# HGRN outputs computed transposed, score products alternating between the two chunk halves, and the head norm through a matrix of means, in a two-layer token mixer with experts

### What is the reference?

```python
def chunk_recurrence(q, k, v, log_f, s0):          # chunks of 64 tokens
    def step(s, xs):
        qc, kc, vc, gc = xs
        b = jnp.cumsum(gc, axis=2)
        b_last = b[:, :, -1:, :]
        o_inter = jnp.einsum('bhtd,bhde->bhte', qc * jnp.exp(b), s)
        diff = b[:, :, :, None, :] - b[:, :, None, :, :]
        rel = jnp.where(mask, jnp.exp(jnp.minimum(diff, 0.0)), 0.0)
        scores = jnp.einsum('bhtd,bhsd,bhtsd->bhts', qc, kc, rel)
        o = o_inter + jnp.einsum('bhts,bhse->bhte', scores, vc)
        s_new = s * jnp.exp(b_last[:, :, 0, :])[..., None] + jnp.einsum('bhsd,bhse->bhde', kc * jnp.exp(b_last - b), vc)
        return s_new, o
...
    o_hg = o_hg * lax.rsqrt(jnp.mean(o_hg * o_hg, axis=-1, keepdims=True) + EPS)
    o_hg = merge_heads(o_hg) * hg_norm_w.astype(jnp.float32) * jax.nn.silu(hg.astype(jnp.float32))
    y_hg = o_hg.astype(h.dtype) @ w_o_hgrn
```

### Which lines change?

Four things move together.
- The output products are transposed: values and state are the stationary operands (128 columns), scores and queries are streamed (64 columns instead of 128). The result has the value dimension on the partitions and lies in `o_two`: 64 columns at the end of bank 6 and 64 at the start of bank 7. Both products by scores come first, then both by the state, behind one wait for both states of the half. The transposed keys move to bank 5, and PE no longer waits for `S` before it transposes them.
- The level products alternate between the two chunks (`j` is now the inner loop).
- The outputs go to `o_head(h)` in place of a used part of `sig[0]`. The norm is one square over all tokens (ACT), two matmuls with the matrix of 1/1024 (`head_sums`, PE), Ln with scale 8 and Exp over all tokens (ACT), and a second multiplication of the gate (DVE). The 6 transposes of a head, its 6 squares and its 6 multiplications by a column are gone.
- The order: the sums of a head stand behind the tile before the second unit of the next head (not the first), its gate in the third; the last head's sums stand before `swapped(0)`. SP loads `rgate` only after the gate of the last head (the norm of that head lies where `rgate` goes).

```diff
@@ SP @@
                 sp.wait_ge(*after("o_evh", L, 2 * spoken(L, UNITS)))
+                sp.wait_ge(*after("hgate", L, HEADS - 1))
                 head_load(L, 1)
+                sp.wait_ge(*after("hgate", L, HEADS))
                 sp.dma_start(rgate[:, :, s0:TOK], ...)
@@ PE @@
-                def head_transposes(h):
-                    pe.wait_ge(*after("on", L, ntile(L) * (h + 1)))
-                    for t in tiles(L):
-                        mm = pe.transpose(pair(6)[:, t * P:(t + 1) * P], oacc[:, t, :], ident)
+                def head_sums(h):
+                    pe.wait_ge(*after("osq", L, h + 1))
+                    for s0, s1 in ((0, 512), (512, TOK)) if L < DEPTH - 1 else ((CTX, 512), (512, TOK)):
+                        mm = pe.matmul(pair(6)[:, s0:s1], meanw, o_norm(h)[:, s0:s1], start=True, stop=True)
                     mm.then_inc(sem("oT_mm"), 1)
...
-                    if u and u % 6 == 0:
-                        head_transposes(h - 1)
+                    if u > 6 and u % 6 == 1:
+                        pe.wait_ge(*after("o_evh", L, 2 * spoken(L, u)))
+                        pe.wait_ge(*after("S", L, HEADS_S(u, 0)))
+                        head_sums(h - 1)
                         yield
-                        pe.wait_ge(*after("hgate", L, h))
...
-                        if q:
-                            pe.wait_ge(*after("S", L, HEADS_S(u, 2 * p_)))
-                        pe.transpose(ps[:, 6, 0:P], KL[:, kslot, p * P:(p + 1) * P], ident).then_inc(sem("kT_mm"), 1)
+                        pe.transpose(ps[:, 5, 0:P], KL[:, kslot, p * P:(p + 1) * P], ident).then_inc(sem("kT_mm"), 1)
...
-                            for j in range(2):
-                                c0 = p * P + j * C
-                                for l in range(LEVELS):
+                            for l in range(LEVELS):
+                                for j in range(2):
+                                    c0 = p * P + j * C
                                     pe.matmul(ps[j * C:(j + 1) * C, 4, l * C:(l + 1) * C], ...)
...
                         pe.wait_ge(*after("kT", L, q + 1))
+                        if u > 6 and u % 6 == 1 and p_ == 0:
+                            pe.wait_ge(*after("hr", L, h))
...
-                            pe.matmul(ps[j * C:(j + 1) * C, 5, 0:P], scT[...], hv[...], start=True, stop=False)
-                            pe.wait_ge(*after("S", L, HEADS_S(u, 2 * p_ + j_)))
-                            mm = pe.matmul(ps[j * C:(j + 1) * C, 5, 0:P], QL[...], S[:, c % 3, :], start=False, stop=True)
+                        pe.wait_ge(*after("S", L, HEADS_S(u, 2 * p_ + 2)))
+                        for j in range(2):
+                            pe.matmul(o_chunk(j), hv[...], scT[j * C:(j + 1) * C, :], start=True, stop=False)
+                        for j in range(2):
+                            mm = pe.matmul(o_chunk(j), S[:, c % 3, :], QL[...], start=False, stop=True)
@@ ACT @@
+                def head_squares(h):
+                    act.activation(o_norm(h)[:, s0:TOK], o_head(h)[:, s0:TOK], ACT.Square).then_inc(sem("osq"), 1)
+                def head_rstd(h):
+                    act.wait_ge(*after("oT_mm", L, h + 1))
+                    link(act.activation(r, pair(6)[:, s0:TOK], ACT.Ln, scale=float(D // P), bias=eps[:]))
+                    act.activation(r, r, ACT.Exp, scale=-0.5).then_inc(sem("hr"), 1)
@@ DVE @@
+            dve.scalar_tensor_tensor(out=x, in0=o_head(h)[:, s0:TOK], scalar=vec[...], in1=x, ...).then_inc(sem("hgate_o"), 1)
+            dve.wait_ge(*after("hr", L, h + 1))
+            dve.tensor_tensor(x, x, o_norm(h)[:, s0:TOK], ALU.mult).then_inc(sem("hgate"), 1)
```

More of the change, by code:

```diff
@@ L275, in tokens, with o_chunk, o_head, o_norm @@
             return pair(b)[:, 256:1024]
+        o_two = pair(6)[:, 448:448 + P]
+        def o_chunk(j):
+            return pair(6)[:, 448 + j * C:448 + (j + 1) * C]
+        def o_head(h):
+            return sig[0][:, h, :] if h < HEADS - 1 else ar(23308, TOK)
+        def o_norm(h):
+            return sig[1][:, h, :] if h < HEADS - 1 else ar(17408, TOK)
         def dram(name, shape, dt=F32):
@@ L455, in _ @@
                         sp.wait_ge(*after("o_evh", L, 2 * spoken(L, UNITS // 2)))
+                        sp.wait_ge(*after("hgate", L, HEADS // 2))
                         for j in range(2):
@@ L729, in _ @@
                         if i == 1:
-                            pe.wait_ge(*after("hgate", L, HEADS))
+                            pe.wait_ge(*after("hr", L, HEADS))
                         if i:
@@ L737, in _ @@
                 pe.wait_ge(*after("wohg", L, 16))
+                pe.wait_ge(*after("hgate", L, HEADS))
                 pe.wait_ge(*after("rg_done", L, HEADS * ntile(L)))
@@ L1033, in _ @@
                         u = UNIT_AT[st]
+                        if u > 6 and u % 6 == 1:
+                            head_rstd(u // 6 - 1)
                         if u + 1 < UNITS:
@@ L1036, in _ @@
                             unit_exp(u + 1)
-                        if u % 6 == 5:
-                            head_norm(u // 6)
+                        if u and u % 6 == 0:
+                            head_squares(u // 6 - 1)
                 def gated_high(i):
@@ L1058, in quarter_high @@
                     act.activation(whi[:, :, cols], ring[:, slot, :, cols], ACT.Copy).then_inc(sem("whi"), 1)
+                head_squares(HEADS - 1)
+                head_rstd(HEADS - 1)
                 log_exp()
@@ L1329, in keys @@
                         dve.wait_ge(*after("pS_mm", L, 2 * u + p_))
[L1330 removed]
+                    dve.tensor_copy(kTs, ps[:, 5, 0:P]).then_inc(sem("kT"), 1)
                 def state(u, p_):
@@ L1394, in _ @@
                     queries(u)
-                    if u and u % 6 == 0:
+                    if u > 6 and u % 6 == 2:
                         head_gate(dve, L, u // 6 - 1)
@@ L1409, in _ @@
                     outputs(u, 1)
-                    if u % 6 == 5:
-                        dve.wait_ge(*after("hr", L, u // 6 + 1))
-                        for t in tiles(L):
-                            dve.tensor_scalar(oacc[:, t, :], oacc[:, t, :], ss[:, 8 + t:9 + t], None, ALU.mult).then_inc(sem("on"), 1)
                 def quarter_low(q):
```

51 lines of the change are left out of this document (22 added, 29 removed).

### What did one profiled run look like?

One profiled execution on the slowest core, in us unless ns is written; L12 is line 12 of the kernel. 1 busy time (PEld: TensorE's weight loads), 2 busy tenths in 40 slices (PEclk: granted clock), 3 DMA queues, 4 the chain that ended last, 5 costly groups with the idle time before them and its releaser, 6 DMA issues. The chain is left out here.

```text
span 3132.1 us, 37276 instructions
## 1 busy us (share of the span) xinstructions
PE 2818.6 (90%) x14002; PEld 1882.1 (60%) x14002; DVE 1311.2 (42%) x2807; ACT 747.1 (24%) x1071; POOL 282.9 (9%) x338
## 2 busy tenths in 40 slices
PE   7898999999987998899998898999988698799994
PEld 1487778877754676344442487687656466444442
DVE  0313766666647322311112415657665632311112
ACT  0322222333322112111111323223333222111112
POOL 0000000000101100111101000010110010111101
PEclk9999999999999999999999999999989899899996
DMA  8711121212241123899997421122224123799992
GB/s 281 266 54 54 43 80 58 67 71 86 80 153 40 65 110 117 285 360 363 351 361 255 174 81 55 56 85 83 77 78 165 37 81 119 257 365 355 355 356 94
DMA packets 271151, 506.74 MB, mean 162 GB/s; under 512 B 13904, under 2 KB 157480, under 8 KB 262056
## 3 DMA queue, kind: packets, MB, share of 16 engines
q1 hardware_dynamic: 257192, 454.50, 40.9%
q0 software_dynamic: 13824, 50.34, 4.2%
HBM read 423.53 MB, written 81.26 MB: 161 GB/s over the span
## 5 line engine op out<-in xcount | busy, mean ns | idle before, releaser
L543 PE MATMUL ps<-hhi,whi 128*128 128x512 f32 (+1 forms) x1440 | 451.8, 376 | 15.4 <-DVE hlo L1259 15.3
L837 PE MATMUL ps<-arena 128*128 128x512 f32 x1024 | 447.6, 595 | 6.5 <-DMA arena<-in_expert_w_up 6.5
L543 PE MATMUL ps<-hhi,wlo 128*128 128x512 f32 (+1 forms) x1440 | 423.2, 356 | 0.0
L543 PE MATMUL ps<-hlo,whi 128*128 128x256 f32 (+1 forms) x1248 | 367.3, 357 | 0.0
L837 PEld LDWEIGHTS ps<-arena 128*128 128x128 f32 x1024 | 195.5, 191 | 252.6 <-issue 252.6
L543 PEld LDWEIGHTS ps<-hhi,whi 128*128 128x128 f32 x1440 | 266.2, 192 | 76.5 <-issue 24.4
L543 PEld LDWEIGHTS ps<-hhi,wlo 128*128 128x128 f32 x1440 | 276.3, 192 | 40.8
L1245 DVE TENSOR_TENSOR wlo<-ring,whi 128x1024 fp32r<-128x1024 f32 x120 | 183.9, 1556 | 248.7 <-ACT whi L965 248.7
L543 PEld LDWEIGHTS ps<-hlo,whi 128*128 128x128 f32 x1248 | 240.6, 193 | 29.4
L854 PE MATMUL ps<-arena 128*128 128x512 f32 x512 | 235.8, 603 | 7.6 <-DVE arena L1648 7.6
L1712 POOL TENSOR_TENSOR arena<-arena,kk 128x1024 f32<-128x1024 f32 (+1 forms) x48 | 106.3, 2214 | 1309.7 <-PE ps L646 808.9
(11 more groups left out here) (260 smaller groups left out, 3814.8 us busy)
## 6 DMA issues: line engine op xcount, KB each, us to landing
arena<-in_expert_w_gate SPq DMA_DIRECT2D x64, 1024.0 KB, 5.9
arena<-in_expert_w_up SPq DMA_DIRECT2D x64, 1024.0 KB, 9.2
arena<-in_expert_w_down SPq DMA_DIRECT2D x64, 1024.0 KB, 8.1
ring<-in_w_in SPq DMA_DIRECT2D x30, 2048.0 KB, 8.3
ring<-in_w_mod SPq DMA_DIRECT2D x24, 2048.0 KB, 8.2
yrow<-arena SPq DMA_DIRECT2D x64, 512.0 KB, 8.4
scr<-arena SPq DMA_DIRECT2D x36, 384.0 KB, 2.3
arena<-scr SPq DMA_DIRECT2D x28, 384.0 KB, 4.1
```

What stands on the lines that cost most here:

```text
L543: mm = pe.matmul(ps[0:lhsT.shape[1], b, c:c + s1 - s0], lhsT, rhs[:, s0:s1], start=first, stop=last)
L837: mm = pe.matmul(ps[:, 2 + b, :], XT[b][:, k, :], WE[b][:, k * 512:(k + 1) * 512], start=k == 0, stop=k == KD - 1)
```

### How fast was the old version?

| | |
|---|---|
| time of the runs shown | 3137.19 us median of 3 (3133.98 to 3148.06) |
| span of the profiled execution | 3132.1 us; its own time is not given apart, and the spread of the runs holds it |
| PE busy | 2818.6 us, 90% of the span |
| DVE busy | 1311.2 us, 42% |
| ACT busy | 747.1 us, 24% |
| recurrence with projection, layer 0 | about 285 to 890 us from the span's start |
| the same, layer 1 | about 1910 to 2390 us |

### What was expected?

PE's own program was taken to bound both recurrences. From 3132.1 us: products -99, norm +3, waits -13.6 and +4.7, seam +2 gave 3029 us of span, 3034 us as median; range 3018 to 3070.

### Did it help?

New time over old: 0.971, so faster.

The changed kernel takes 3048.2 us, the median of 4 runs (3046.13 to 3051.53), beside 3135.6 us for the kernel before on the same chip: a ratio of 0.971, with a 95% interval of 0.970 to 0.973. It is 87 us faster; I had forecast 103 us. Run again for the experiments it took 3045.7 us (5 runs, 3040.96 to 3048.37), 0.971 with an interval of 0.969 to 0.972.

The account below looks back on a forecast made before the run.

Parts of the forecast that it names:

- The likeliest case: Whole kernel: both product groups shorten as summed, 3029 us of span, 3034 us measured; own range 3018 to 3055, chance 0.67.
- Score group: PE's level products, 80 groups: alternating column halves run side by side, 1.59 to 0.96 us, 0.63 us less each.
- the 0.05 us for the first weights: Start of each score group on PE: 0.05 us for the first weight load, which nothing hides, within the 0.96 us.
- Output group: PE's transposed output products, 80 groups: 1.44 to 0.83 us, 0.61 us less each; bounds 0.42 and 0.82.
- The norm: Six transposes per head replaced by two matmuls on PE: +3 us; new DVE and ACT operations hide behind PE.
- Waits that go: PE waits at head starts, for the memset, and at unit 18 of layer 1 vanish or shrink: 13.6 us less.
- The load of the ring: Layer 1, unit 18: the load ACT waits for is issued earlier since the square stands later; estimated 2 us saved.
- Waits that come: PE waits that appear or grow, at units 16 and 20 and for Ln and Exp: 4.7 us more.
- the `hr` waits: State group waits until Ln and Exp have left bank 6, three heads of layer 1: under 0.4 us each, 1 us.
- the slack of unit 13: Layer 1: the kT copy ends 1.37 us before PE needs it; 1.24 us gets used, so no stall.
- The seam: Behind the recurrence: later rotation, gate and `rgate` load, mostly hidden; 2 us more for both layers, bounds 0 and 9.
- The sum's clock: PE's granted clock taken as 0.96 in both recurrences, as before; a lower one would cost its share of every term.

Follow-up runs that it names:

- e1_score_halves: The changed kernel with score products back in the old order, one chunk half after the other, transposed outputs kept: 3090.9 us, 0.986 of the kernel before.
- e2_only_alternating: The kernel before with only the score products alternating between chunk halves; outputs, norm and gate as they were: 3097.7 us, ratio 0.987.

### Why was the prediction right, and where its numbers were off?

The forecast was 3034 us in a range of 3018 to 3070; measured were 3048 and 3046. The likeliest case is the one that happened: both groups of products got shorter by what I had summed. I had 12 to 14 us too much, from the clock and from the waits. By its steps:

- *Score group.* Forecast 0.96 us, measured 0.96. That two column halves run side by side, which I read from four records in the earlier trace rows, is shown by the pairs in the trace and by the two runs that undo it and do it alone. Both give 49 to 52 us of products against 80 x 0.63 = 50. The 0.05 us for the first weights, which no row of mine had by itself, is there too: the second pair starts 0.106 us behind the first, the later ones 0.059. The page of the Trainium skill that I weighed (TensorE: Matmul & The Clock Gate, Part 3, "What overlaps and what doesn't") lets a weight load overlap a running matmul only where the row groups differ; the trace, with a pair every 0.059 us, does not agree here. Another section of that page, "Measured speedup vs the span model", states 2.38 times for three column tiles; these runs, where two column halves go side by side and a group takes 0.96 instead of 1.59 us, 1.65 times, agree with it, and I had not weighed it.
- *Output group.* Forecast 0.83 us, measured 0.86. With the outputs alone (`e1_score_halves` against before) the products are 28 + 20 us shorter; the term was 29 + 20, less 3 for the norm.
- *The norm.* Its 3 us are in the 58.4 us of layer 0 (forecast 60 - 1.8) and the 39.1 of layer 1 (39 - 1.4). By the distances of starts the sums of a head take 1.10 and 0.67 us where the transposes took 0.57 and 0.36: 2.5 us for the six heads. Both terms were too big (1.46 and 0.86 in layer 0: the 0.14 us of a transpose was busy time by count, and their starts lie 0.095 us apart), and their difference was right.
- *Waits that go.* Units 6, 12 and 18 of layer 0 have no wait before the first transpose, and unit 15 fell to 4.31 us, as forecast. Net of what came, layer 0 got 4.5 us where I had 6.7; the rest is in the next step. Wrong in layer 1: unit 18 was to give 2 us and its wait went from 5.68 to 6.14 us. The load of the ring did come forward, as I had it: ACT waits half as long for it as in the earlier trace rows.

```profile
2196.93 1.06 ACT L989 ACTIVATE whi<-ring 128x1024 fp32r<-128x1024 f32 x1 [2.97 <-DMA ring<-in_w_in]
```

But PE comes sooner by as much, since its wait of 1.48 us and the transposes ahead of unit 18 are gone and the output group is shorter. Counted from the last output group of unit 17, ACT goes on after 11.0 us instead of 14.7, and PE's wait begins after 11.7 instead of 15.8. I had moved the one and left the other.
- *Waits that come.* Unit 16 of layer 1 got 1.8 us (0.83 to 2.62; forecast 1.9). Unit 20 of layer 0 went to 5.39 (1.2; forecast 1.1). But I had put the new gate and norm operations of DVE down as hidden behind PE, and listed only units 16 and 20 and the `hr` waits. That does not hold everywhere: the gate stands ahead of the copy at units 8 and 14 of layer 0 (0.68 and 0.67 us). The waits for `hr` came to 0.4 us (forecast 1). The additional piece delays unit 14 of layer 1 (1.23 to 2.77 us) as it does unit 20, shown by the run without it; I had it for unit 20 alone. And the copy of unit 12 waits for a chain that starts from ACT (1.70 to 3.06 us). That the slack of unit 13 was used up I saw; that units with less slack become waits I did not follow through.
- *The seam.* Forecast 2 us, measured nothing. From the last transpose to the first retention gate it was 43.6 and 38.4 us and is 41.8 and 36.9; 1.2 us of each are the shorter last scores and outputs. The longer wait for `rgate` (1.65 us instead of 0.29, in layer 0 alone) is there. What DVE no longer waits for ACT (1.39 us instead of 4.85) doesn't pay for it, since DVE only comes later to tables that ACT ends when it ends. What does are two waits for PE's scores of the retention, between the tables and the gate, which the changed kernel doesn't have:

```profile
916.47 0.69 DVE L1444 TENSOR_TENSOR arena<-ps,arena 128x512 f32<-128x512 f32 x1 [0.38 <-PE ps L712]
917.98 1.35 DVE L1444 TENSOR_TENSOR arena<-ps,arena 128x512 f32<-128x512 f32 x3 [0.82 <-PE ps L712]
```

From the tables to the gate it is 13.3 us before and after.
- *The sum's clock.* "The sum takes it as 0.96": this is the step that failed most, ahead of the waits. In layer 1 the clock was 0.93 and 0.94, and 8 to 11 us of 39 were lost there. The prediction named it as the easiest way to be wrong, but priced it at nothing. In `e2_only_alternating` it takes 15 of 22 us.

Together, in the recurrences: 99 - 3 = 96 us of products forecast, 97 to 98 measured; 9 us of waits less forecast, 2 to 4 measured; clock 0 forecast, -4 in layer 0 and +11 in layer 1 in one execution, +2 and +8 in the other. That leaves the recurrences 92 us shorter where I had 105. Outside of them the span is 4 us longer (2074 and 2078 us). The time at half clock there was 179 us before and 193 and 187 us in the two executions after; half of the difference is 4 to 7 us. But that part takes 2073 to 2085 us in the traces of the experiments, so no run here ties the 4 us to the change.

What stays open: why the same wait (3.06 us at unit 10 of layer 1) is followed by half clock after the change and not before, and what gives the length of a stretch. The runs show that filling a wait takes its stretch away; they don't show what makes a short wait costly in one kernel and free in another.

### What carries over to other kernels?

Count the records that can run side by side before counting columns: products that write different halves of the output partitions cost one slot a pair here when the order alternates (0.96 us a score group), and 1.59 us a group when they are ordered by half. When PE's own work shrinks in a loop that other engines feed, price the clock: look where waits like those of 1.7 to 6 us here will stand afterwards, and take half of a stretch at half clock, as it follows such waits now (3.41 or 6.83 us mostly), as an estimate for each wait that is new or grows. A saved wait of a microsecond can be worth nothing, because it comes back at the next unit or in the clock: two edits that each took one away gave nothing measurable alone. In the filled kernel they are part of the fastest one, but that they made it so is not shown.

### What did the runs show of the hardware that I had not expected?

- In the recurrences PE's granted clock is 0.5 in stretches of 3.41 to 17.07 us that begin at waits of PE. 57 useless products in such waits took 17 to 19 us off the changed kernel, 56 took 12 us off the one before, with the same results; 79 to 92 us at half clock became 13 and 17. The mean granted clock over the whole span is 0.956 to 0.961 before the change, 0.952 to 0.955 after it and 0.953 to 0.955 with the alternation alone.
- A load issued 4.5 us sooner landed no sooner (19.4 us instead of 14.6 us to landing), while loads of 2 MB and more were under way on the same queue.
